# One-core model kernel: the first stage in another order, with the first weight chunk loaded in three parts

## The edit

The first weight chunk (chunk 1) comes in three transfers instead of one (512, 512 and 1024 words a partition), set between the pieces' transfers; the two new parts' arrivals are counted on semaphores that are used later too, whose later counts go up by 16. DVE squares X blocks 2 and 3, which ScalarE did, and the activation of c stands ahead of its squares of blocks 6 and 7. The last sum of squares comes behind piece 0, and DVE copies piece 0. Pieces 2 and 3 run back to back and are folded behind each other, as are pieces 4 and 5 but for one dense step between their folds; step-size products are spread differently. One of the fillers is gone. The second and third part of the chunk are split later on ScalarE and DVE, so that input block 1 comes ahead of them. In the output projection one low half of a weight chunk is made at step 7 in place of 4.

```diff
...
     return GROUP_UNITS.get(u - later, 0)
 
 
-SQ_AT = {"x": 0, "y0": 6, "y1": 10, "y2": 14, "y3": 18, "out": 22, "so": 30, "wo": 46, "fd": 54}
+SQ_AT = {"x": 0, "y0": 4, "y1": 8, "y2": 12, "y3": 16, "out": 20, "so": 28, "wo": 44, "fd": 52}
 SA_AT = {"x": 0, "y0": 2, "y1": 5, "y2": 8, "y3": 11, "out": 14, "so": 21, "wo": 35, "fd": 42}
 SUM_AT = {"x": 1, "y0": 2, "y1": 3, "y2": 4, "y3": 5, "out": 6, "so2": 7, "so": 8, "wo": 9, "fd": 10}
 
...
     step_raw = raw[:, 0, 0:256].rearrange("p (k n) -> p k n", k=8)
     in_parts = {1: {0: 1, 2: 2}, 2: {0: 3}}
     zeros = R
+    l_part = {512: l_ow, 1024: l_or}
+    part_landed = lambda i, c1: (l_part[c1], 16) if i == 1 and c1 <= 1024 else (l_raw[i % 2], 16 * (i // 2 + 1))
 
     blk = ctx.enter_context(nc.Block())
 
...
 
         e.dma_start(X[:, 0:4, :], xT[:, 0:4, :]).then_inc(l_x0, 16)
         e.dma_start(X[:, 4:8, :], xT[:, 4:8, :]).then_inc(l_x, 16)
+        first_chunk = wstream[starts[1]:starts[1] + 128 * 2048].rearrange("(p n) -> p n", p=128)
+
+        def first_part(c0, c1):
+            e.dma_start(raw[:, 1, c0:c1], first_chunk[:, c0:c1]).then_inc(part_landed(1, c1)[0], 16)
+
         for i in range(8):
             ada_first(i)
             if i == 1:
-                chunk(1)
+                first_part(0, 512)
+            if i == 3:
                 chunk(0)
+                first_part(512, 1024)
+            if i == 5:
+                first_part(1024, 2048)
         chunk(2)
         e.dma_start(cc[:, :], con).then_inc(l_con, 16)
         e.dma_start(cbc[:, :], crow.partition_broadcast(128)).then_inc(l_cr, 16)
...
                 if kind in ("hi", "vb"):
                     chunk(token_chunk(kind) + i2 + 2)
                     if kind == "vb" and i2 == 0:
-                        w.wait_ge(l_ow, 16)
+                        w.wait_ge(l_ow, 32)
                         e.dma_start(HK[:, :, :], scratch[16:20, :].partition_broadcast(128)).then_inc(l_or, 16)
                 else:
                     behind(kind, 2 * i2)
...
         w.wait_ge(s_zero, 2)
         for i in range(3):
             e.matmul(aux[0][:, :], zeros[:, 0:128], zeros[:, :], start=True, stop=True)
-        for k, squared, n in ((0, s_sq, 1), (1, s_sq, 2), (2, s_sqa, 1), (4, s_sq, 5), (5, s_sq, 6), (6, s_sqa, 2)):
-            w.wait_ge(squared, n)
-            x = e.matmul(aux[0][:, :], ones0, xsq[:, k, :], start=(k == 0), stop=(k == 6))
-        x.then_inc(s_sum, 1)
+        squares_at = {0: (s_sq, 1), 1: (s_sq, 2), 2: (s_sqa, 1), 4: (s_sq, 3), 5: (s_sq, 4), 6: (s_sqa, 2)}
+
+        def sum_squares(k):
+            w.wait_ge(*squares_at[k])
+            return e.matmul(aux[0][:, :], ones0, xsq[:, k, :], start=(k == 0), stop=(k == 6))
+
+        for k in (0, 1, 2, 4, 5):
+            sum_squares(k)
         piece(0)
+        sum_squares(6).then_inc(s_sum, 1)
+        fold(0)
         piece(1)
-        keep_busy(1)
-        fold(0)
         keep_busy(1)
         fold(1)
         keep_busy(4)
         run(take(cv01, 1))
         piece(2)
+        piece(3)
+        fold(2)
+        fold(3)
         run(take(cv01, 1))
-        fold(2)
-        piece(3)
         step_sizes(0)
-        fold(3)
+        step_sizes(1)
+        run(take(cv01, 1))
         piece(4)
-        step_sizes(1)
+        piece(5)
         fold(4)
         run(take(cv01, 1))
-        piece(5)
+        fold(5)
+        step_sizes(2)
+        piece(6)
+        step_sizes(3)
+        fold(6)
         run(take(cv01, 1))
-        fold(5)
-        piece(6)
         piece(7)
-        fold(6)
-        step_sizes(2)
+        step_sizes(4)
         fold(7)
+        run(take(cv01, 1))
+        step_sizes(5)
         run(cv01)
-        for k in range(3, 8):
-            step_sizes(k)
+        step_sizes(6)
+        step_sizes(7)
 
 
         def in_proj(g):
...
         own(e.memset(sel[:, :], 0.0))
         for i in range(4):
             e.memset(sel[32 * i:32 * i + 1, :], 1.0)
-        w.wait_ge(s_sq, 4)
-        e.tensor_tensor(xsq[:, 2, :], xsq[:, 2, :], xsq[:, 3, :], ALU.add).then_inc(s_sqa, 1)
-        w.wait_ge(l_x, 16)
-        for k in (6, 7):
-            x = e.tensor_tensor(xsq[:, k, :], X[:, k, :], X[:, k, :], ALU.mult)
-        own(x)
-        e.tensor_tensor(xsq[:, 6, :], xsq[:, 6, :], xsq[:, 7, :], ALU.add).then_inc(s_sqa, 1)
+        def two_squares(k):
+            for n in (k, k + 1):
+                x = e.tensor_tensor(xsq[:, n, :], X[:, n, :], X[:, n, :], ALU.mult)
+            own(x)
+            e.tensor_tensor(xsq[:, k, :], xsq[:, k, :], xsq[:, k + 1, :], ALU.add).then_inc(s_sqa, 1)
+
+        w.wait_ge(l_x0, 16)
+        two_squares(2)
         w.wait_ge(l_vec, 16)
         w.wait_ge(s_sg, 1)
         own(e.tensor_scalar(cact[:, :], sg[:, :], 1.0, None, ALU.add))
         own(e.reciprocal(cact[:, :], cact[:, :]))
         e.tensor_tensor(cact[:, :], cact[:, :], vcol("c"), ALU.mult).then_inc(s_c, 1)
+        w.wait_ge(l_x, 16)
+        two_squares(6)
         lg = vcol("lb")
         e.tensor_tensor(lbt[:, 0:4], lg, lg, ALU.subtract).then_inc(s_lb, 1)
         e.memset(U[0][:, 0:3], 0.0)
...
         own(e.tensor_tensor(lbt[:, 0:4], lbt[:, 0:4], lbt[:, 4:8], ALU.mult))
         own(e.tensor_tensor(lbt[:, 4:8], lbt[:, 0:4], lbt[:, 0:4], ALU.subtract))
         e.tensor_scalar(lbt[:, 8:12], lbt[:, 4:8], -1.0, 1.0, ALU.mult, ALU.add)
+        w.wait_ge(s_mv, 1)
+        e.tensor_copy(AP[0][:, :], aux[1][:, 0:256]).then_inc(s_cp, 1)
 
         def rest_part(i, c0, c1, high, low):
 
             c = slice(c0, c1)
-            w.wait_ge(l_raw[i % 2], 16 * (i // 2 + 1))
+            w.wait_ge(*part_landed(i, c1))
             w.wait_ge(*high)
             e.tensor_tensor(wlo[:, i % 2, c], raw[:, i % 2, c], whi[:, i % 2, c].bitcast(F32), ALU.subtract).then_inc(low, 1)
 
...
             w.wait_ge(l_x, 16)
             w.wait_ge(s_rr, 1)
             normed("in", 2 * i, G1[:, 0:8])
-            ada_out(2 * i + 1)
             if i == 0:
+                ada_out(1)
                 rest_part(1, 0, 512, (s_hi4, 1), s_lo4)
                 w.wait_ge(s_ada, 2)
                 low_shifted("in", 0, ada[:, 0:8])
                 normed("in", 1, G1[:, 0:8])
-                rest_part(1, 512, 1024, (s_hi4, 2), s_lo4)
                 low_shifted("in", 1, ada[:, 0:8])
                 rest_step_sizes()
             else:
                 normed("in", 2 * i + 1, G1[:, 0:8])
+                if i == 1:
+                    rest_part(1, 512, 1024, (s_hi4, 2), s_lo4)
+                if i == 2:
+                    rest_part(1, 1024, 2048, (s_hi, 2), s_lo)
+                ada_out(2 * i + 1)
                 w.wait_ge(s_ada, 2 * i + 2)
                 low_shifted("in", 2 * i, ada[:, 0:8])
                 low_shifted("in", 2 * i + 1, ada[:, 0:8])
-            if i == 0:
-                rest_part(1, 1024, 2048, (s_hi, 2), s_lo)
 
         for i in range(4):
             finish_first(i)
...
                 for step in range(8):
                     if n == 0 and step < 4:
                         low("out0", 4 + step, Y[:, 4 + step, :])
-                    if step == 4 and n % 2 == 0:
+                    if step == (7 if n == 2 else 4) and n % 2 == 0:
                         behind("out", n)
                     if step == 6 and n in (5, 6):
                         ada_dot(11 + n)
...
             yield from idle(8)
             for h in range(7):
                 for n in {4: (0, 1), 5: (2, 3)}.get(h, ()):
-                    w.wait_ge(l_or, 16)
+                    w.wait_ge(l_or, 32)
                     w.wait_ge(s_hoc, 4)
                     own(e.scalar_tensor_tensor(HQ[:, n, :], HQ[:, n, :], vcol("onorm"), HK[:, n, :], ALU.mult, ALU.mult))
                     w.wait_ge(s_hg, 4)
...
 
         e.dma_start(cv[:, :], vec).then_inc(l_vec, 16)
         lnexp()
-        for k in range(6):
+        for k in (0, 1, 4, 5):
             w.wait_ge(l_x if k > 3 else l_x0, 16)
             square(X[:, k, :], xsq[:, k, :])
-            if k == 3:
+            if k == 1:
                 w.wait_ge(l_vec, 16)
                 e.activation(sg[:, :], vcol("c"), ACT.Exp, scale=-1.0).then_inc(s_sg, 1)
 
...
         own(e.activation(g2[:, :], g2[:, :], ACT.Exp, scale=0.5))
         w.wait_ge(s_sum, 1)
         rsqrt(aux[0][:, :], D, R[:, :]).then_inc(s_rr, 1)
-        piece_copy(0)
         piece_copy(1)
 
         def high_part(i, c0, c1, high):
 
             c = slice(c0, c1)
-            w.wait_ge(l_raw[i % 2], 16 * (i // 2 + 1))
+            w.wait_ge(*part_landed(i, c1))
             e.activation(whi[:, i % 2, c], raw[:, i % 2, c], ACT.Copy).then_inc(high, 1)
 
+        high_part(1, 0, 512, s_hi4)
         for i in range(4):
-            for k in (2 * i, 2 * i + 1):
-                if k == 0:
-                    high_part(1, 0, 512, s_hi4)
-                if k == 1:
-                    high_part(1, 512, 1024, s_hi4)
-                w.wait_ge(s_ada, 2 * i + 2)
-                high_shifted("in", k, ada[:, 0:8])
```

(13 more changed lines are left out.)

## The computation

```python
def _rmsnorm(x, g):
    xf = x.astype(jnp.float32)
    xf = xf * lax.rsqrt(jnp.mean(xf * xf, axis=-1, keepdims=True) + EPS)
    return (xf * g.astype(jnp.float32)).astype(x.dtype)

def _modulate(x, g, shift, scale):
    return _rmsnorm(x, g) * (1.0 + scale[:, None, :]) + shift[:, None, :]
...
    c_act = jax.nn.silu(c)
...
        shift, scale, gate = jnp.split(c_act @ ada_w[i] + ada_b[i], 3, axis=-1)
        h = _modulate(x, norm_g[i], shift, scale)
        y = _mamba2_mixer(h, m_in_w[i], ...)      # begins with h @ in_w
```

## Where the time went without the edit

| what | value |
| --- | --- |
| time, median of three runs | 1488.93 us (1488.75 to 1489.31) |
| profiled execution: its own time, its span | 1489.0 us, 1487.1 us |
| TensorE busy | 1479.1 us, 99% of the span |
| DVE, ScalarE, GpSimd busy | 959.2, 674.5, 99.2 us |
| granted TensorE clock, 40 slices | 9 tenths or more in each |
| DMA in the first of 40 slices | 395 GB/s, 9 tenths busy |
| HBM read, written | 174.83 MB, 4.30 MB |

### Its profile

One profiled execution on the slowest core, in us unless ns is written; L12 is line 12 of the kernel. 1 busy time (PEld: TensorE's weight loads), 2 busy tenths in 40 slices (PEclk: granted clock), 3 DMA queues, 4 the chain that ended last, 5 costly groups with the idle time before them and its releaser, 6 DMA issues.

```text
span 1487.1 us, 19779 instructions
## 1 busy us (share of the span) xinstructions
PE 1479.1 (99%) x8054; PEld 1191.8 (80%) x8054; DVE 959.2 (65%) x1232; ACT 674.5 (45%) x968; POOL 99.2 (7%) x68
## 2 busy tenths in 40 slices
PE   9999999999999999999999999999999999999998
PEld 5788888878888877778888877788888888888887
DVE  5869899998896788845468367745544434432445
ACT  4656566764452567754223445423332222322232
POOL 0000001011300000024000000000300000000210
PEclk9999999999999999999999999999999999999999
DMA  9344354434586322223212342132222322232223
GB/s 395 122 152 160 114 171 142 156 105 151 205 315 216 114 85 71 73 85 115 86 61 84 115 143 85 58 106 93 95 104 85 112 87 95 104 106 78 100 100 127
DMA packets 49314, 184.60 MB, mean 124 GB/s; under 512 B 4116, under 2 KB 21012, under 8 KB 33096
## 3 DMA queue, kind: packets, MB, share of 16 engines
q1 hardware_dynamic: 32400, 174.76, 32.9%
q10 hardware_dynamic: 16824, 8.58, 2.4%
HBM read 174.83 MB, written 4.30 MB: 120 GB/s over the span
## 4 chain that ended last, share of the span: by engine, by line
PE 97%; DVE 2%; issue 1%; DMA 0%; ACT 0%; DVEq 0%; ACTq 0%
PE bank L768 26%; PE bank L770 26%; PE bank L769 26%; PE bank L1111 1%; PE tt L1088 1%; PE bank L1028 1%; PE bank L1030 1%; PE bank L1029 1%; PE tt L923 1%; PE zz L1257 1%; PE zz L1100 1%; PE zz L1099 1%; PE bank L1270 1%; PE tt L891 1%; PE zz L1191 1%; PE tt L1244 1%
## 5 line engine op out<-in xcount | busy, mean ns | idle before, releaser
L768 PE MATMUL bank<-HH,whi 128*128 128x512 f32 x1336 | 538.0, 403 | 0.4 <-DVE HL L1368 0.3
L770 PE MATMUL bank<-HH,wlo 128*128 128x512 f32 x1336 | 521.5, 390 | 0.0
L769 PE MATMUL bank<-HL,whi 128*128 128x512 f32 x1336 | 520.7, 390 | 0.0
L1416 DVE TENSOR_TENSOR wlo<-raw,whi 128x2048 fp32r<-128x2048 f32 (+1 forms) x129 | 262.9, 2040 | 97.9 <-ACT whi L2240 91.1
L768 PEld LDWEIGHTS bank<-HH,whi 128*128 128x128 f32 x1336 | 251.0, 188 | 62.4 <-issue 11.9
L770 PEld LDWEIGHTS bank<-HH,wlo 128*128 128x128 f32 x1336 | 250.7, 188 | 53.6
L769 PEld LDWEIGHTS bank<-HL,whi 128*128 128x128 f32 x1336 | 251.3, 188 | 49.7 <-issue 2.6
L2240 ACT ACTIVATE whi<-raw 128x2048 fp32r<-128x2048 f32 (+1 forms) x107 | 202.3, 1891 | 137.5 <-PE bank L770 111.1
L2922 POOL TENSOR_TENSOR SRT<-SRT 128x512 f32<-128x512 f32 x47 | 81.7, 1737 | 644.8 <-ACT SRT L2274 643.1
L770 PE MATMUL bank<-FH,wlo 128*128 128x512 f32 x176 | 68.5, 389 | 0.0
L769 PE MATMUL bank<-FL,whi 128*128 128x512 f32 x176 | 68.5, 389 | 0.0
(11 more groups left out here) (380 smaller groups left out, 2131.4 us busy)
## 6 DMA issues: line engine op xcount, KB each, us to landing
raw<-wstream SPq DMA_DIRECT2D x113, 1024.0 KB, 4.8
aslot<-tstream SPq DMA_DIRECT2D x24, 512.0 KB, 3.7
AD<-tstream SPq DMA_DIRECT2D x24, 512.0 KB, 5.4
A<-astream SPq DMA_DIRECT2D x8, 1024.0 KB, 17.8
AC<-scratch ACTq DMA_DIRECT2D x16, 512.0 KB, 5.2
QD<-QD SPq DMA_DIRECT2D x16, 256.0 KB, 4.0
raw<-wstream SPq DMA_DIRECT2D x4, 768.0 KB, 4.1
X<-xT SPq DMA_DIRECT2D x2, 1024.0 KB, 6.7
```

The costliest lines, as they stand in the source:

```text
L768: e.matmul(o, wh[:, k, c], hi[:, kb0 + k, :], start=first and k == 0, stop=False)
L769: e.matmul(o, wh[:, k, c], lo[:, kb0 + k, :], start=False, stop=False)
L770: x = e.matmul(o, wl[:, k, c], hi[:, kb0 + k, :], start=False, stop=last and k == kb - 1)
L1416: x = e.tensor_tensor(wlo[:, i % 2, c], raw[:, i % 2, c], whi[:, i % 2, c].bitcast(F32), ALU.subtract)
```

## On the chip

New time over old: 1.0018, so close to no change.

The changed kernel takes 1491.08 us as the median of 15 runs (1490.62 to 1492.71), the kernel before 1488.93 us in 15 runs beside them (1488.40 to 1489.42): a ratio of 1.0018, 95% interval 1.0011 to 1.0025, so it is slower by a little under 0.2%. The profiled execution took 1490.62 us with a span of 1488.8 us, 1.7 us more span than before.

The account below looks back on a forecast made before the run. TensorE was taken to bound the kernel, with 1479.1 us of a 1487.1 us span. Terms -1.0 + 2.0 + 1.2 - 0.8 were summed to near +1.3 us, giving 1490.1 us, range 1487.0 to 1491.8.

Parts of the forecast that it names:

- The start gains 1.0 us: First stage: the first dense product, at 19.04 us before, should start about 1.0 us sooner; one filler is also gone.
- A serial chain of 5.3 us against 3.3 us of TensorE work, so 2.0 us idle: Behind piece 3: the third input block hangs on about 5.3 us of helper work, so TensorE idles near 2 us.
- Fold 6 waits 1.2 us: Before fold 6: its copy waits behind two HH blocks and the 1.23 us low part, about 1.2 us more.
- Paired folds and removed waits give 0.8 us back: First stage: folding pairs and the removed waits should save near 0.8 us against the new idle time.
- The low half moved in the output projection is worth nothing, or 0.2 us: Later output projection: the moved half of a weight chunk was priced at zero, or -0.2 us.
- All behind the stage carries its shift to the end: After the hand-over at 43.84 us: whatever moves it should move the end by as much, since later waits hardly exist.

## Review

### Why the prediction was right

The forecast was 1490.1 us, between 1487.0 and 1491.8, with a small loss made of a gain at the start (1.0 us), two new waits (2.0 and 1.2 us) and a saving (0.8 us). These four terms make 1.4 us, not the 1.3 us given for their sum. The time is 1491.08 us, 2.15 us above the kernel before where the forecast had 1.2. The gain and the two waits came as described; the saving did not come, and the clock had no term.

The main cause of the loss is the order of the work on DVE and ScalarE behind piece 3. The addition that releases the third block's HH stands behind the weights of the step-size products, two normalised blocks and a low weight part, while TensorE, which now has pieces 2 and 3 behind each other, runs out of work and waits 1.92 us; fold 6 waits 0.76 us for a copy that stands behind two HH blocks. Moving only the additions ahead, with everything else of the change in place, brought the hand-over, the first product of the next projection block, from 45.56 to 43.94 us (43.84 in the kernel before) and the time to 1489.26 us against 1489.07 us.

- *The start gains 1.0 us.* Right: the first dense product came at 18.01 us in place of 19.04. With the new places of the transfers taken back, that product stayed at 18.05 us but piece 3 started 2.09 us later: the places make the new order of the pieces possible and are not the gain at the start. Which of the other alterations gives the 1.0 us was not tried.
- *A serial chain of 5.3 us against 3.3 us of TensorE work, so 2.0 us idle.* Right: 5.36 us from the copy of piece 3 to the dense step, and a wait of 1.92 us. Its parts were tried one by one: the additions moved ahead took 0.97 us from the wait, the step weights made earlier 0.66 us, and piece 4 put into it filled 1.02 us; with all three no wait was left in the stage.
- *Fold 6 waits 1.2 us.* Right in kind, too large: 0.76 us.
- *Paired folds and removed waits give 0.8 us back.* This is the step that failed. From the first dense product to the hand-over the stage grew from 24.80 to 27.55 us, by 2.75 us. The new waits less the one of 0.33 us that went away make 2.35 us; 0.40 us more is added where the forecast had counted a saving. Counted from start to start without the recorded waits, the dense steps took what they took before and the pieces 0.14 us less, but the folds 0.13 us more (the second of the first pair starts 0.58 us behind the first, when its copy is there) and the step-size products 0.43 us more. A wait is recorded only from the end of a product (0.40 us), while in a row the next product starts after 0.23 us; behind a step-size product TensorE now starts so late three times, both new waits among them, and did once before. So the stage lost 1.72 us, not 1.4. That it was no more is in part luck: the wait of fold 6, taken 0.44 us too large, hid half of the saving that did not come.
- *The low half moved in the output projection is worth nothing, or 0.2 us.* Right as far as the traces show, for it was not taken back alone: the shift against the kernel before is 1.72 us ahead of that projection and 1.65 us behind it.
- *All behind the stage carries its shift to the end.* Right: 1.72 us at the hand-over, 1.75 us at the last output block.

What the forecast had no term for is the clock. Six of 15 executions took about 1.4 us more than the others (medians 1492.35 and 1490.95 us), at a mean granted clock of 0.998, and these six lie above the forecast range. That the median does not is luck too: with eight such executions in 15 it would. With three products that nobody reads put into the idle stretch, the hand-over came at the same moment (45.62 us) and none of 11 times lay above 1491.66 us; nor was the mean clock 0.998 in any of 43 executions of four kernels with that stretch shortened or filled by work. The profiled execution of the changed kernel was one without that loss, so the halved clock itself was seen only in the kernel with the transfers put back: 0.50 of full between 26 and 28 us, behind a wait of 1.38 us. There the hand-over came 2.16 us later and piece 3 had started 2.09 us later, so the half clock cost it less than 0.1 us: the slower products ran inside a wait. That the same thing costs the six executions their 1.4 us was not seen directly. The nine other times lie 2.0 us above the kernel before (1490.95 against 1488.93), 0.3 us more than the two traces differ: the traced execution is the quickest of the 15, and no trace shows where the others lose the rest.

### What to carry to other kernels

Where one engine is full, a new order is priced by walking the chain of the helpers from the event that starts it to the product that waits, in their queue order, and setting beside it what the full engine can do in the meantime: this gave 2.0 us for a wait of 1.92. Work that nobody needs yet (a later weight part, step sizes) belongs behind the small operation that releases another engine, not ahead of it. An idle stretch on TensorE, even one whose length another engine sets, can go with a lower clock: six of 15 executions with a wait of 1.92 us took about 1.4 us more, and none of 11 with fillers in it, so a filler there is not always wasted.

### What the runs showed of the hardware

The granted clock fell to half behind a short wait. With the transfers put back, TensorE ran two pieces with waits of 0.39 and 1.38 us ahead of them around 20 to 23 us and then got 0.76 of its clock from 24 to 26 us, 0.50 from 26 to 28 (1.2 of 2.4 GHz), and all of it again from 30 us on. The dense products of the slow stretch are recorded with 0.63 us and start every 0.43 us, against 0.39 and 0.23. The Trainium skill, page "TensorE: Matmul & The Clock Gate", section "What's actually happening", says that the clock gate was seen at two levels only, 1.2 and 2.4 GHz. The stretches agree, with 0.50 and 1.00, and values between them only at the edges. In the traced execution of the changed kernel the clock stayed at 1.00 behind the wait of 1.92 us, so such a wait does not lower it every time.

A transfer far behind the stage took longer in every trace with the change. Near 305 us ScalarE asks for a block of exponents (AC) and starts on it when it is there: 5.0 us after the request in the kernel before, 6.2 to 7.0 us in the seven traces with the change. The kernel with only the additions moved ahead shows it best, for its ScalarE and DVE stand 0.1 us behind the kernel before up to the request (303.44 and 303.33 us). First the kernel before, then that one:

```profile
308.31 2.45 ACT L2421 ACTIVATE E<-AC,atk 128x128 f32<-128x128 f32 x8 [5.06 <-DMA AC<-scratch]
310.42 2.46 ACT L2447 ACTIVATE E<-AC,atk 128x128 f32<-128x128 f32 x8 [7.07 <-DMA AC<-scratch]
```

A sum of squares near 328 us, for which TensorE never waited in the kernel before, then waits for GpSimd: 0.90 us in that kernel, 0.77 us with all three orders altered, 0.20 us in the changed kernel. The low half moved in the output projection does not start this: in that kernel it is made at 321.67 us (318.15 us before), 11 us behind the late block. What slows the transfer stays open.
